# Hybrid SSD and attention layer on eight cores: queues without drains, whole-precision output products around the last fold, an earlier root, later store waits and later weighing

## The diff under test

- In the columns stage the drains of TensorE are gone. Whoever reuses a buffer of weights waits for the semaphore of the tile's last product instead.
- q's root is taken before the decay matrices' shares and exponentials on ScalarE; on VectorE the low part of q comes after the decay matrices. The matrices are made in rounds 1 to 8 instead of 2 to 9. In the last round the y tile is stored after six small tiles instead of four.
- The stage no longer waits for its stores of y and of the small tiles; the scan stage waits for them before the loads that read them. Loads in the scan stage are reordered, and TensorE waits for B only after x of the own tokens has been turned.
- The two context chunks are weighed a second time after the loop, not beside their first weighing.
- The first four SSD row tiles of the output product (`WHOLE = 4`) use whole 32-bit operands, one product instead of three: for the first 128 tokens within attention's last fold, for the other 128 at the start of the output stage. ScalarE scales these four tiles of `w_out` in attention's steps 5 and 6; they aren't split any more.

```diff
@@ -57,6 +57,7 @@
 W_EARLY = 16
+WHOLE = 4
 BLOCKS = [(0, CTX)] + [(CTX + 512 * i, 512) for i in range(SEQ // 512)]
@@ -814,10 +815,9 @@
         w_landed = [sem(f"cm_w_landed{s}") for s in range(W_RING)]
-        out_stored = [sem(f"cm_out_stored{s}") for s in range(RING)]
         pair_landed, matrix_stored = [[sem(f"cm_{a}{s}") for s in range(2)] for a in ("pair_landed", "matrix_stored")]
         cs_of_head = dram["cs"].rearrange("(d h) t -> h d t", d=2)
-        FIRST_MATRICES = 2
+        FIRST_MATRICES = 1
         matrix_rounds = range(FIRST_MATRICES, FIRST_MATRICES + SSD_HEADS // 2)
@@ -827,16 +827,19 @@
         plain += [(OFF_Z + m * P, dram["z"][:, m]) for m in range(WIDTH // P)]
-        BEFORE_Y = 4
+        BEFORE_Y = 6
         per_round = [GROUPS, 2] + [1] * 7 + [7]
         q_in = [j - 1 if 1 <= j <= Q_JOBS else None for j in range(XB_TILES)]
-        columns, round_at = [], []
+        columns, round_at, last_products = [], [], []
         for j in range(XB_TILES):
             columns.append(OFF_XBC + j * P)
+            last_products.append((acc_done, NB * (j + 1)))
             columns += [plain[m][0] for m in range(first_plain[j], first_plain[j + 1])]
             columns += [OFF_Q + q_in[j] * P] if q_in[j] is not None else []
+            smalls = len(columns) - len(last_products)
+            last_products += [(small_done, len(columns) - (j + 1) - smalls + 1 + n) for n in range(smalls)]
         def smalls_before(j):
@@ -854,7 +857,8 @@
                 if i >= W_RING:
-                    sync.wait_ge(w_used, i - W_RING + 1)
+                    done, count = last_products[i - W_RING]
+                    sync.wait_ge(done, count)
                 sync.dma_start(w_raw[i % W_RING], w_in[:, :, columns[i]:columns[i] + P]).then_inc(
@@ -1027,7 +1030,6 @@
                                      width).then_inc(small_done, 1)
-                    pe.drain().then_inc(w_used, 1)
                     n += 1
@@ -1075,7 +1076,8 @@
                     if i >= HI_RING:
-                        act.wait_ge(w_used, i - HI_RING + 1)
+                        done, count = last_products[i - HI_RING]
+                        act.wait_ge(done, count)
                     act.activation(w_hi[i % HI_RING], w_raw[i % W_RING], ACT.Copy).then_inc(w_hi_done, 1)
@@ -1184,15 +1186,16 @@
                     square_q(last_q)
+                take_x(j, range(2, 3))
+                if last_q is not None:
+                    root_q(last_q)
                 if j in matrix_rounds:
                     front_shares(j)
-                take_x(j, range(2, 4))
+                take_x(j, range(3, 4))
                 if j == 0:
                     exponentials(j)
-                if last_q is not None:
-                    root_q(last_q)
                 take_x(j, range(4, NB))
@@ -1213,11 +1216,6 @@
                     store_y(j)
-            act.wait_ge(y_stored, 16 * XB_TILES)
-            for s in range(RING):
-
-                act.wait_ge(out_stored[s], 16 * len(plain) // RING)
-
             act.wait_ge(hi_stored, 16 * Q_JOBS)
@@ -1462,11 +1460,12 @@
                     rotate_q(q_in[j - 1])
-                    low_q(q_in[j - 1])
                 if j in matrix_rounds:
                     matrices(j)
+                if j and q_in[j - 1] is not None:
+                    low_q(q_in[j - 1])
                 if j == 0:
@@ -1580,6 +1579,11 @@
         halves = [(c, part) for c in (1, 0) for part in range(2)]
+
+        def gated_half(n):
+            c, part = halves[n]
+            return gated[:] if part else y_whole[:, c].rearrange("p m t -> p (m t)")
+
         sb("below_keys", [P, 16400])
@@ -1596,10 +1600,15 @@
                 sync.dma_start(xb[:, m % 2], src[starts[m] // OWN]).then_inc(landed[m % 2], 16)
+            for s in range(RING):
+
+                sync.wait_ge(out_stored[s], 16)
+            sync.dma_start(ct[:], dram["c"]).then_inc(c_landed, 16)
+            sync.dma_start(near[:], io["near"]).then_inc(near_landed, 16)
+
+            sync.wait_ge(y_stored, 16 * XB_TILES)
             sync.dma_start(bt[:], src[OWN_CELL][:, X_T:]).then_inc(b_landed, 16)
             load_block(1)
-            sync.dma_start(near[:], io["near"]).then_inc(near_landed, 16)
-            sync.dma_start(ct[:], dram["c"]).then_inc(c_landed, 16)
             load_block(2)
@@ -1607,6 +1616,9 @@
                     sync.dma_start(d_skip[:], io["d_skip"].broadcast_to([P, SSD_HEADS])).then_inc(skip_landed, 16)
+            for s in range(RING):
+
+                sync.wait_ge(out_stored[s], 16 * (GROUPS + 2 * WIDTH // P) // RING)
             sync.dma_start(z[:], dram["z"]).then_inc(z_landed, 16)
@@ -1637,7 +1649,6 @@
                     pe.wait_ge(own_x_landed, 16)
-                    pe.wait_ge(b_landed, 16)
                 else:
@@ -1648,6 +1659,9 @@
                     pe.transpose(ps_x[n % 2][:, t * P:(t + 1) * P], x[:, t, cut], keep["ident"][:])
+                if m == 0:
+
+                    pe.wait_ge(b_landed, 16)
                 for g in range(GROUPS):
@@ -1657,7 +1671,7 @@
                 n = v if v < N else v - PER
-                pe.wait_ge(x_taken, v + 1 if v < AGAIN else AGAIN + 1 + 2 * (n - AGAIN) + (v >= N))
+                pe.wait_ge(x_taken, v + 1)
                 pe.wait_ge(b_taken, n + 1)
@@ -1894,8 +1909,6 @@
                 weigh(n)
-                if n >= AGAIN:
-                    weigh(n + PER)
                 if n < FIRST + 2:
@@ -1903,6 +1916,8 @@
                     decay_weights(WEIGHTS_AT.index(n))
+            for v in range(N, N + PER):
+                weigh(v)
             add(OTHERS)
@@ -1919,20 +1934,19 @@
                 c, part = halves[n]
-                cut = slice(part * 512, (part + 1) * 512)
-
-                dve.wait_ge(hi_done, n + 1)
-                dve.tensor_tensor(t_lo[:, c, cut], gated[:, n % 2], t_hi[:, c, cut].bitcast(F32),
-                                  ALU.subtract).then_inc(lo_done, 1)
+                if part:
+
+                    dve.wait_ge(hi_done, n // 2 + 1)
+                    dve.tensor_tensor(t_lo[:, c], gated[:], t_hi[:, c].bitcast(F32), ALU.subtract).then_inc(lo_done, 1)
             for n, (c, part) in enumerate(halves):
                 dve.wait_ge(y_turned, n + 1)
-                if n >= 2:
+                if n == 3:
                     dve.wait_ge(squared, n - 1)
-                    dve.wait_ge(lo_done, n - 1)
-                dve.tensor_tensor(gated[:, n % 2].rearrange("p (m t) -> p m t", t=P),
+                    dve.wait_ge(lo_done, 1)
+                dve.tensor_tensor(gated_half(n).rearrange("p (m t) -> p m t", t=P),
                                   ps_b[n % 2][:].rearrange("p (m t) -> p m t", t=P),
@@ -1951,7 +1965,15 @@
     return dram["q"].rearrange("s (g r) d (n t) -> s n g d r t", r=Q_PER_KV, t=P)
-def stage_attention(nc, sem, io, keep, dram, ya, w_raw, w_early, w_landed, early, first_loads):
+def whole_products(pe, ps_ssd, y_whole, w_raw, w_early, n, c):
+
+    at = n * D_MODEL + c * 512
+    for k in range(KD, KD + WHOLE):
+        pe.matmul(ps_ssd[:, at:at + 512], y_whole[:, n, k - KD], w_raw[:, w_early.index(k), c * 512:(c + 1) * 512],
+                  start=(k == KD), stop=False)
+
+
+def stage_attention(nc, sem, io, keep, dram, ya, y_whole, w_raw, w_early, w_landed, ps_ssd, early, first_loads):
@@ -2281,6 +2303,13 @@
                 last.then_inc(folded, 1)
+            def first_products(c):
+
+                pe.wait_ge(w_scaled, WHOLE)
+
+                pe.wait_ge(chunk_top, N_CH * GROUPS_ALL)
+                whole_products(pe, ps_ssd, y_whole, w_raw, w_early, 0, c)
+
             def body(st):
@@ -2291,7 +2320,11 @@
                     if st.fold and u == fold_at(st):
+                        if not st.scores:
+                            first_products(0)
                         fold_group(st)
+                        if not st.scores:
+                            first_products(1)
                     if st.shift and u == shift_at(st):
@@ -2337,6 +2370,13 @@
                         act.activation(from_fold[:], ps_x[:], ACT.Copy).then_inc(read_fold, 1)
+                    if st.m in (5, 6) and u in (4, 8):
+                        k = KD + 2 * (st.m - 5) + (u == 8)
+
+                        act.wait_ge(w_landed[k], 16)
+                        act.activation(w_raw[:, w_early.index(k)], w_raw[:, w_early.index(k)], ACT.Copy,
+                                       scale=keep["cols"][:, ROW_SSDG + k - KD:ROW_SSDG + k - KD + 1]).then_inc(
+                                           w_scaled, 1)
                     if st.shift and u == shift_at(st) + 1:
@@ -2462,7 +2502,7 @@
     K2, HALF = 2 * WIDTH // P, 512
-    ssd_tiles, attn_tiles = list(range(KD, K2)), list(range(KD))
+    ssd_tiles, attn_tiles = list(range(KD + WHOLE, K2)), list(range(KD))
     order = ssd_tiles + attn_tiles
@@ -2518,21 +2559,23 @@
                 else:
```

(76 more changed lines are left out.)

7 lines of the change are left out of this document (3 added, 4 removed).

## What the kernel has to compute

```python
h = rms_norm(x, norm_g) * (1 + scale) + shift            # latent and context tokens
p = h @ w_in            # columns: k, v | x, B, C for the SSD (1536) | dt | q | attention gate | z
xbc = silu(dwconv_centred(p[xbc], conv_w, conv_b))       # 5 taps along the tokens
q, k = axial_rope(rms_norm(q, q_norm_g)), axial_rope(rms_norm(k, k_norm_g))
y_l = bidirectional_ssd_scan(xbc, softplus(dt), a_neg)   # starts from the context's final states
y_l = y_l + d_skip * x_part
y_a = softmax(q @ k.T / 8) @ v * silu(g_attn)            # 16 query heads, 4 key heads, 2304 keys
y_s = rms_norm(y_l * silu(z), ssd_norm_g)
out = rms_norm(x + gate * (concat([y_a, y_s]) @ w_out), final_g)
```

## The kernel as it stood

| | us |
|---|---|
| median of the two runs | 1002.97 |
| the two runs | 995.04, 1010.9 |
| the profiled execution, its own time | 995.04 |
| its span on the slowest core (core 7) | 993.2 |
| spans of the cores | 976.9 to 993.2 |
| TensorE busy on core 7 | 850.2 (86%) |
| VectorE busy | 652.6 (66%) |
| ScalarE busy | 391.3 (39%) |
| GpSimd busy | 177.2 (18%) |

### Its profile

The page is one execution under the profiler, slowest core; times in us unless marked ns, Lnnn a source line. Parts: engine busy times, 40 slices in busy tenths (PEclk is TensorE's granted clock), DMA queues, the critical chain, the costliest instruction groups (busy, mean ns, idle before and its releaser), DMA issues. The chain is left out here.

```text
span 993.2 us, 11737 instructions; the slowest of 8 cores (976.9 to 993.2 us)
## 1 busy us (share of the span) xinstructions
PE 850.2 (86%) x4369; PEld 616.3 (62%) x4369; DVE 652.6 (66%) x845; ACT 391.3 (39%) x688; POOL 177.2 (18%) x156
## 2 busy tenths in 40 slices
PE   4788789958998999989999968878699999999596
PEld 1267779946886877877787756545344333344285
DVE  1367998423764856686576656768767687876683
ACT  2366575331234345435533522101135334355441
POOL 0010111000100000000000000100336456666450
PEclk9979899978999999999999998989589899999799
DMA  7974122241363753555366457840743634000101
GB/s 211 311 215 135 59 65 70 64 99 44 77 136 103 164 130 110 136 133 141 92 173 136 117 165 256 290 107 1 179 96 109 180 109 133 11 12 6 66 19 43
DMA packets 111523, 116.73 MB, mean 118 GB/s; under 512 B 7753, under 2 KB 96745, under 8 KB 109291
## 3 DMA queue, kind: packets, MB, share of 16 engines
q1 hardware_dynamic: 94603, 98.68, 37.4%
q10 hardware_dynamic: 16864, 17.30, 5.0%
HBM read 89.45 MB, written 26.51 MB: 117 GB/s over the span
## 5 line engine op out<-in xcount | busy, mean ns | idle before, releaser
L2323 ACT ACTIVATE at_prob<-at_ps_s 128x512 f32<-128x512 f32 x144 | 80.6, 596 | 111.1 <-PE at_ps_s L2214 109.9
L717 PE MATMUL cm_acc<-h_hi,cm_w_hi 128*128 128x512 f32 (+1 forms) x320 | 119.2, 372 | 2.2 <-issue 2.2
L718 PE MATMUL cm_acc<-h_lo,cm_w_hi 128*128 128x512 f32 (+1 forms) x320 | 117.8, 368 | 0.0
L2367 DVE TENSOR_REDUCE at_top<-at_ps_max 128x2 f32<-128x1024 f32 (+1 forms) x80 | 85.5, 1113 | 47.8 <-PE at_ps_max L2234 47.3
L1286 DVE SCALAR_TENSOR_TENSOR cm_y<-cm_cells,cols,cm_y 128x2336 f32<-128x2336 f32 x40 | 105.9, 2648 | 0.4
L719 PE MATMUL cm_acc<-h_hi,cm_w_lo 128*128 128x512 f32 (+1 forms) x280 | 103.1, 368 | 0.0
L2170 POOL TENSOR_TENSOR at_sum_pool<-at_sum_pool,at_prob 128x1024 f32<-128x1024 f32 x32 | 77.7, 2427 | 68.9 <-ACT at_prob L2323 67.7
L2261 PE MATMUL at_ps_o<-at_prob,at_v 128*64 128x512 f32 x288 | 81.2, 646 | 0.0
L717 PEld LDWEIGHTS cm_acc<-h_hi,cm_w_hi 128*128 128x128 f32 x320 | 60.3, 188 | 13.1 <-issue 3.2
L718 PEld LDWEIGHTS cm_acc<-h_lo,cm_w_hi 128*128 128x128 f32 x320 | 60.4, 189 | 9.5
L1247 POOL TENSOR_TENSOR cm_cells<-cm_cells,cm_halo 128x14 f32<-128x14 f32 (+1 forms) x40 | 8.9, 252 | 316.4 <-ACT cm_cells L1086 316.4
(11 more groups left out here) (299 smaller groups left out, 2061.3 us busy)
## 6 DMA issues: line engine op xcount, KB each, us to landing
cm_w_raw<-in_w_in_dram SPq DMA_DIRECT2D x27, 512.0 KB, 7.9
xb_t<-cm_y ACTq DMA_DIRECT2D x10, 1152.0 KB, 4.8
ow_xb<-xb_t SPq DMA_DIRECT2D x8, 1280.0 KB, 8.0
staging<-in_ada_w_dram SPq DMA_DIRECT2D x4, 2048.0 KB, 24.9
x_low<-in_x_t_dram SPq DMA_DIRECT2D x4, 2048.0 KB, 21.4
ou_early_raw<-in_w_out_dram SPq DMA_DIRECT2D x16, 512.0 KB, 7.3
first_w<-in_w_in_dram SPq DMA_DIRECT2D x9, 512.0 KB, 7.9
cm_gate_raw<-in_ada_w_dram SPq DMA_DIRECT2D x8, 512.0 KB, 6.7
```

The costliest lines, as they stand in the source:

```text
L717: pe.matmul(bank, w_hi[:, k], h_hi[:, k, tok:tok + width], start=(k == 0), stop=False)
L718: pe.matmul(bank, w_hi[:, k], h_lo[:, k, tok:tok + width], start=False, stop=False)
L2323: act.activation(pair_of(st.m, u // 2)[:, u % 2], ps_s[:, (u % 2) * HEADS_Q:(u % 2 + 1) * HEADS_Q], ACT.Exp).then_inc(exp_done, 1)
L2367: dve.tensor_reduce(top[:, r:r + 2, x:x + 1], pair, AX.X, ALU.max).then_inc(chunk_top, 1)
```

## Expected

TensorE was taken to set the pace in columns and output stage, alternating with VectorE in the scan. 10 + 10 + 3 + 2.5 + 7 - 1 = 31 us, taken as 28, from 995 makes 967; predicted 969 us, between 957 and 985.

## Timing with the edit

The edit saved 4.1% of the run time.

| | before | after |
|---|---|---|
| median, us | 999.49 (10 runs) | 959.35 (11 runs) |
| ratio, with its 95% interval | | 0.9592 (0.956 to 0.9624) |
| the profiled execution, its own time | 995.04 | 961.29 |
| its span on the slowest core | 993.2 (core 7) | 959.5 (core 6) |

Executions in which a die was granted a lower TensorE clock are left out of the ratio; it means 41 us of 999.49. The two profiled executions lie 34 us apart. Where these went is read from the first and last start of TensorE's groups on every core; the table gives the medians over eight cores, in us. Rounds count from 0; TensorE's work on the columns begins at about 208 us, where the first row ends, and not at 245.

A forecast was written before the change was run, and what follows sets the result against it.

The forecast's parts named there:

- Drains: Columns, tile ends: without drains TensorE starts its next product sooner, 8 to 13 us less, entered as 10.
- The early root: Columns: the wait of q's turning for the rotation, 13.1 us in eight rounds, nearly goes, 10 us less.
- What VectorE's chain would keep: Columns, rival: VectorE's chain through ScalarE, nearly as long as a round, keeps some gain; 31 us taken as 28.
- The lower clock for denser rounds: Columns, way to a slower time: a tenth less clock over 350 us costs 35 us, 1016 us; chance of slower 0.04.
- The stage change: Columns to scan: the stores' landing overlaps the stage change, but B still waits for the later y store; 3 us less.
- The scan: Scan: weighing the context later takes two weighings of 1.2 us from ahead of the 4.91 us wait; 2.5 us less.
- The output stage: Output: half the SSD products become whole, eight in and behind the fold; net 7 us less, scalings give back 1 us.

## Review

### Why the prediction was right, and which steps of it missed

The forecast was 969 us, between 957 and 985, and faster by over 2% with a chance of 0.74. The kernel took 959.35 us in the median, a ratio of 0.9592 (0.956 to 0.9624): the side and the range were right, the gain was 41 us where 28 were forecast. (Its terms add up to 31.5 us; with 3 taken off they lead to 967, not 969.)

**The main cause is TensorE's lost time in rounds 2 to 9 of the columns stage.** They took 265.7 us before and 241.9 after, 24 of the 34 us that lie between the two profiled executions. Two parts of the change share it, and each was measured alone. Without drains in the kernel before, these rounds took 254.3 us (the middle of two cores); with only the early root, 251.1; and with drains put back into the changed kernel, 252.6. So the drains cost 11.4 us alone and 10.7 once the root is early, and the root 14.5 alone and, by the difference of 254.3 and 241.9, about 12.4 without drains (that stretch also holds the earlier matrix rounds). About 5 of the 24 us are one longer wait for q's rotation and the lower clock around it: the one core that had neither before took 260.3 us, where the median was 265.7.

**Drains: right in kind and size, wrong in two places.** The forecast was 8 to 13 us. There are 21 tile ends between the first and the last large product of rounds 2 to 9. At 14 of them a drain made the next product start 0.54 us after the last one (573.51 to 574.05 us on core 7), where inside a tile it is 0.12 (573.39 to 573.51):

```profile
573.39 0.28 PE L718 MATMUL cm_small<-h_lo,cm_w_hi 128*128 128x256 f32 x1
```

At the 7 that lie behind q's turning it was 0.53 us instead of 0.03. This is 14 x 0.42 + 7 x 0.50 = 9.4 us. The page's "issue" showed 8.5 us for all tiles, since it counts from the modelled end of a product; the start-to-start distance gives the true price. With drains put back that nobody waits for, the four cores at full clock took about 9 us more there. In round 9 the same step bought nothing by itself: with the drains alone gone its small tiles took 27.3 us as before, as an output buffer held by a store stopped TensorE for 2.6 us instead. In round 1 it bought nothing either (see VectorE's chain below). No view of the profile lists the drains; the trace does record them. By the Trainium skill, Perfetto Trace Analysis, "Sequencer-only Instruction (DRAIN, etc)", the profile reports of such an instruction its execution, and not its wait for a semaphore. These drains wait for none, and even so the reported time is not their price: on core 7 before, one is recorded from 571.49 us for 2.35 us, while the last product ahead of it starts at 573.51 and the next at 574.05.

**The early root: right at the same clock, and more was won with the clock.** The forecast was 10 us for the wait of q's turning for its rotation, and the run with the early root alone gave 14.5 in rounds 2 to 9. The recorded waits there were 11.0 us (median of the cores), and all of them went. Before, core 2 had the shortest waits, and its granted clock was 1.00 in all of these rounds:

```profile
PE cm_turn L984 <- DVE cm_q_work L1399: 8.8, 8, 1.1
```

It took 260.3 us, and with the early root the six cores at 1.00 took 251.0 to 251.5: about 9 us. The other 5 us are the difference of 265.7 and 260.3. On the seven other cores the product behind the first turning came 3.3 to 5.2 us after the one ahead of it, where core 2 had 1.5, and in that idle time or just behind it the granted clock fell to its lower level, 1.2 GHz, for 3 to 7 us, so that the mean of these rounds was 0.98 to 0.99. With the early root alone there was no such wait, and six cores stayed at 1.00. The forecast had no term for this. How the root did it is plain from VectorE's waits in the columns stage, before (core 7) and after (core 6):

```profile
DVE cm_q_rstd L1373 <- ACT cm_q_rms L1147: 50.1, 8, 7.8
```

```profile
DVE cm_q_rstd L1371 <- ACT cm_q_rms L1149: 15.7, 8, 2.0
```

VectorE stood still for 50.1 us while the root waited behind the matrices' shares, copies of products, a table load and two exponentials on ScalarE; now 15.7. In the timeline of ScalarE on core 7 before, the exponentials and the root load a table each:

```profile
418.65 1.28 ACT L1175 ACT_TABLE_LOAD   x1
419.95 0.72 ACT L1175 ACTIVATE cm_pair<-cm_pair 128x256 f32<-128x256 f32 x2
420.69 1.28 ACT L1147 ACT_TABLE_LOAD   x1
421.99 0.30 ACT L1147 ACTIVATE cm_q_rms<-cm_q_ss,eps 128x4 f32<-128x4 f32 x1
```

The order doesn't save a load; it takes one load and two exponentials out of the way of a value that TensorE needs. The Trainium skill, ScalarE: Activation LUTs, "What ACT_TABLE_LOAD costs", gives 1283 ns for the load and with a flush 2.66 us for a switch. The trace agrees on the load (1.28 us) and not on the sum: the next function starts 1.30 us after the load does.

**What VectorE's chain would keep: nothing in rounds 2 to 9, and about the forecast in round 1.** Three of 31 us were taken off because VectorE's and ScalarE's chain was held to be nearly as long as a round. In the changed kernel TensorE waited 0 to 2.0 us in all of rounds 2 to 9, and on three cores not at all: the early root shortened that very chain, which the step left out. But round 1, which now makes decay matrices too, took 37.1 us in the median (36.1 on the one core at full clock), where it had taken 35.2; four tile ends without drains should have made it 1.7 shorter. TensorE waited there for VectorE's split of the weights (1.9 us on core 6). So some 3.6 us were kept in this round. With the drains put back it took 35.3 us. Whether the matrices in this round or something else held the split was not tried.

**The lower clock for denser rounds, the way to a slower time, did not come.** In rounds 2 to 9 of the changed kernel the granted clock was 0.99 to 1.00 on all eight cores, against 0.98 to 1.00 before: fewer gaps, no lower clock. The time of 1016 us that was given for this case does not follow from the forecast's own terms: 967 and 35 us are 1002, and without both gains of the columns 1022.

**The stage change: the step missed.** Forecast were 3 us less for stores that land during it. From the last small product to the products of B and C it took 17.1 us before and 18.3 after. SyncE's timeline after, on core 6, shows it:

```profile
560.57 0.36 SPq L936 DMA_DIRECT2D cm_own_x<-xb_t  x1
563.40 0.35 SPq L1606 DMA_DIRECT2D ow_ct<-c_t  x1
563.80 0.64 SPq L1607 DMA_DIRECT2D ow_near<-in_near_dram  x1
572.24 0.32 SPq L1610 DMA_DIRECT2D ow_bt<-xb_t  x1
```

The stage did begin early, at 563.4 us, but the load of B waits for y's store until 572.2. That store was issued at 560.69, after the sixth small tile, just behind the 1 MB load of the own x, and took 11.5 us to land. Before, on core 7, it had been issued at 583.28, 1.4 us ahead of that load, and took 5.6. The two transfers (what, queue, KB, us from issue to landing), before and after:

```profile
xb_t<-cm_y ACTq DMA_DIRECT2D x1, 1152.0 KB, 5.6
cm_own_x<-xb_t SPq DMA_DIRECT2D x1, 1024.0 KB, 8.5
```

```profile
xb_t<-cm_y ACTq DMA_DIRECT2D x1, 1152.0 KB, 11.5
cm_own_x<-xb_t SPq DMA_DIRECT2D x1, 1024.0 KB, 6.8
```

It is so on all cores: 5.4 to 7.8 us for the store before, 9.8 to 11.7 after. So the forecast knew that y's store would be issued later, and missed that it would then land behind own x's load. Moved ahead again, after the fourth tile, the store landed in 5.7 to 8.5 us, the stage change was 3.7 us shorter and the last small tiles 2.3 longer. Taken together, last tiles and stage change fell by 3.6 us from the kernel before to the changed one (45.0 to 41.4). With drains put back into the changed kernel the same two together took 40.3 us, no more than without them, so TensorE is not what bounds them; own x's load then was issued 2.4 to 3.0 us ahead of the store, and the store landed in 6.3 to 9.0 us. What the runs show is that y's path, from the convolution over the store to the load of B, sets this time, and that the store's time goes with the order and distance of the two issues; a run that moves own x's load alone was not made.

**The scan: right.** Weighing the context later was to give 2.5 us. Alone it took 2.1 us off the way to the first product within a chunk (63.4 to 61.3), and the longest wait for the state fell from 4.9 to 2.8 us. In the changed kernel this stretch was 62.3 us, 1.1 less than before, with 59.6 to 65.0 on its cores; why not more is open.

**The output stage: right in its mechanism, 2 us short.** Forecast were 7 us less for the whole products, and 1 us given back in attention by the scalings. From attention's last value product to the last output product the time fell by 9.2 us, from 59.2 to 50.0, and attention grew by 0.5. With the whole products alone undone the two stretches were 6.7 and 52.6 us, as before. The parts: 2.6 us less between the last fold product and the first of the output stage (7.2 to 4.6), and 5.9 us less in the SSD products (23.94 to 7.11 + 10.93). The forecast put half of 23.94 at 11 us; it is 12.0. The missing term is the clock. Before, the granted clock fell to its lower level, 1.2 GHz, in the idle time ahead of the fold (at 930.3 us on core 7) and stood there until 943.9, 4 us into the output stage; the products there came 0.43 us apart instead of 0.23, and the 96 took 0.249 us each, and the 48 after the change 0.228. For 96 that is 2.1 us. TensorE now works through the fold and up to the stage's first product, and the granted clock from the fold to the last output product was 1.00 on six cores, where it had been 0.89 on all. Where it was not (means of 0.85 and 0.83 on two cores, which were granted 0.81 for most of it) the stretch from the last fold product on took 49.5 and 50.6 us instead of 44.0, against 52.5 before: two thirds of its gain and more was gone.

**What is open.** The stretches of both traces add up to 35 us, and the timed runs differ by 41. Six of these are the choice of the profiled executions: that of before was 4.5 us faster than its median, that of after 1.9 slower. The start, up to the first large product, was 1.9 us longer in the profiled execution after; the change does not touch it, and no run explains it.

### What to carry to other kernels

Price a drain, or any order that no view lists, by the start-to-start distance of the products around it against that inside a tile, not by the idle time that a page gives, and count only the tiles at which TensorE is what the stage waits for. Where a small value that TensorE needs stands in a queue behind work with another table, move it ahead: the time to win is the wait on TensorE, and the chain that seemed the next limit gets shorter too. A store that is no longer waited for at the end of a stage is still waited for by the first load that reads it, so move its issue and not only its wait, and see what then stands behind it on the queue and which large load is issued ahead of it.

### What the runs showed of the hardware

- Whole 32-bit products of 512 columns took 7.11 us for eight, 0.89 us each, against 0.228 us for one of the three products of split operands: 3.9 times. So whole operands cost 0.89 against 3 x 0.228 = 0.68 us on TensorE, and save the splits of ScalarE and VectorE. The Trainium skill, FP8 and Floating Point Precision, "TensorE Precision Notes", counts four passes for true FP32, and the trace agrees.
- TensorE held a granted clock of 0.99 to 1.00 for 242 us on all eight cores at once, with waits of at most 2.0 us in all. The Trainium skill, TensorE: Matmul & The Clock Gate, Part 1, tells of a limiter that takes a die to 13/16 of the clock when three of its cores run dense products. In this stretch of this execution the trace does not agree. In the run with the drains alone gone it agrees in the level, and not in that a whole die shares it: the first die's cores and two of the second's were granted 0.81 from about 238 to 400 us and later, and the second die's other two were back at 1.00 from 282 us on. The six took 261.4 to 265.9 us for rounds 2 to 9, the two 252.1 and 256.5.
- A drain costs TensorE about the same whether or not a semaphore hangs on it: between two small tiles the next product started 0.54 us after the last with one and 0.50 without, against 0.12 without a drain; behind q's turning 0.53 and 0.49, against 0.03.
- A store of 1152 KB beside a load of 1024 KB of the same core: issued 1.4 to 1.7 us ahead of the load it landed in 5.4 to 7.8 us and the load in 7.7 to 9.3 (eight cores of the kernel before); issued 0.1 to 0.7 us behind it, the store took 9.8 to 11.7 and the load 6.1 to 6.8 (eight cores of the changed kernel).
